# HGRN2 and dilated attention: gating with z moved behind a step's last level, and first matmuls that do not wait for constants

## What was changed

In the HGRN phase, TensorE waits for the constants (ones, gain, level masks, sequence table) only behind its first six eighths, and VectorE only ahead of its first level product. GpSimd multiplies the output of step n-1 by z behind the last level of step n. SyncE waits only for that output before it loads step n+1, and stores the gated output and loads z at the end of its step, behind the unit stores. In the attention phase, TensorE no longer waits for `gain_set`, and ScalarE waits for it behind its first two weight conversions.

```diff
--- before.py
+++ after.py
@@ -777,7 +777,6 @@
             pe.matmul(ss_ps[:, 0:width(n)], ones_i[:, :], sq[:, 0:width(n)], start=True, stop=True).then_inc(s["ss_done"], 1)
 
         def tensor_program(pe):
-            pe.wait_ge(const_in, 64)
             done = 0
 
             def fill(count):
@@ -790,6 +789,7 @@
                 gap = SAMPLE_FILL if sample(n) else PROMPT_FILL
                 if n == 0:
                     fill(gap[0])
+                    pe.wait_ge(const_in, 64)
                     level_product(pe, n, 0)
                 else:
                     level_product(pe, n, 0)
@@ -957,7 +957,6 @@
             dve.memset(ones[:, :], 1.0).then_inc(s["ones_set"], 1)
             dve.memset(state[:, 0, :], 0.0).then_inc(s["ones_set"], 1)
             dve.wait_ge(s["ones_set"], 2)
-            dve.wait_ge(const_in, 64)
             for n in range(STEPS):
                 w, L = width(n), levels(n)
                 sums_of_logs(dve, n)
@@ -977,6 +976,8 @@
                                       seq[:, :].unsqueeze(2).broadcast_to([NS, SB, P]), ALU.mult).then_inc(s["vseq_done"], 1)
                 else:
                     dve.tensor_tensor(q_in[:, 0:w], q_neg(n), e_b[:, 0:w], ALU.mult).then_inc(s["qin_done"], 1)
+                if n == 0:
+                    dve.wait_ge(const_in, 64)
                 for r in range(1, L + 1):
                     scaled_queries(dve, n, r)
                     take_level(dve, n, r - 1)
@@ -1000,8 +1001,6 @@
                 pool.wait_ge(s["l_done"], before(n, 8, 4) + r - 1)
             pool.tensor_tensor(out, k, d, ALU.mult).then_inc(s["xk_done"], 1)
 
-        GATED_AT = 3
-
         def gate_outputs(pool, n):
             w = width(n)
             pool.wait_ge(s["out_done"], n + 1)
@@ -1026,8 +1025,8 @@
                     if (n, r) in halves_at:
                         weights_low(pool, *halves_at[n, r])
                         load_weights(pool, *next_half(*halves_at[n, r]))
-                    if n and r == GATED_AT:
-                        gate_outputs(pool, n - 1)
+                if n:
+                    gate_outputs(pool, n - 1)
             gate_outputs(pool, STEPS - 1)
 
 
@@ -1065,9 +1064,7 @@
             for n in range(STEPS):
                 h = head_of(n)
                 if n:
-                    sp.wait_ge(s["gated"], n)
-                    sp.dma_start(dr["o_b"][head_of(n - 1)][:, cols(n - 1)], o_out[:, 0:width(n - 1)]).then_inc(o_stored, 16)
-                    load_z(sp, n)
+                    sp.wait_ge(s["out_done"], n)
                     if n + 1 < STEPS:
                         load_step(sp, n + 1)
                     if part_of(n - 1) == 3:
@@ -1081,6 +1078,10 @@
                 for r in range(levels(n) + 1):
                     for unit in units_at.get((n, r), ()):
                         store_unit(sp, unit)
+                if n:
+                    sp.wait_ge(s["gated"], n)
+                    sp.dma_start(dr["o_b"][head_of(n - 1)][:, cols(n - 1)], o_out[:, 0:width(n - 1)]).then_inc(o_stored, 16)
+                    load_z(sp, n)
             for unit in units_at.get(None, ()):
                 store_unit(sp, unit)
             sp.wait_ge(s["gated"], STEPS)
@@ -1399,7 +1400,6 @@
                 sample_turn_output(pe, b)
 
         def tensor_program(pe):
-            pe.wait_ge(s["gain_set"], 2)
             for k8 in range(0, first_k(0)):
                 eighth(pe, k8)
                 if k8 % 8 == 7 and 8 < k8 <= 8 * 20 + 7:
@@ -1496,9 +1496,9 @@
 
         def scalar_program(act):
             act.preload_act_table_set("natural_log_exp_and_others")
-            act.wait_ge(s["gain_set"], 2)
             for half in range(2):
                 weights_high(act, 1, half)
+            act.wait_ge(s["gain_set"], 2)
             for unit in range(21):
                 if unit:
                     root(act, unit - 1)
```

## The computation

```python
h = rmsnorm(x) * (1 + scale) + shift
qa, ka, va, za, qb, fb, ib, zb, ga, gb = split(h @ w_in)
# branch A: 24 heads of 64, three groups (window, dilation) = (128,1), (512,4), (2048,16)
o_a = dilated_attention(rmsnorm(qa), rmsnorm(ka), va)          # joined by softmax denominators
branch_a = (o_a * silu(za)) @ w_ba
# branch B: HGRN2, 4 heads, key and value dim 128
f = lb + (1 - lb) * sigmoid(fb)
S_t = diag(f_t) S_{t-1} + outer(1 - f_t, i_t);  o_t = S_t^T silu(q_t)
o_b = rmsnorm(o_b, o_gain)
branch_b = (o_b * silu(zb)) @ w_bb
y = x + gate * ((sigmoid(ga) * branch_a + sigmoid(gb) * branch_b) @ w_o)
```

## Baseline

| what | value |
|---|---|
| median time | 3098.62 us |
| the profiled execution | 3103.42 us, span 3101.6 us, mean granted TensorE clock 0.963 |
| TensorE matmul busy | 2851.3 us (92%) |
| VectorE busy | 1133.5 us (37%) |
| ScalarE busy | 1018.7 us (33%) |
| GpSimd busy | 491.1 us (16%) |
| HGRN phase | from about 824 us to about 1469 us |
| attention phase | from about 1473.5 us |

### Its profile

One profiled execution on the slowest core, in us unless ns is written; L12 is line 12 of the kernel. 1 busy time (PEld: TensorE's weight loads), 2 busy tenths in 40 slices (PEclk: granted clock), 3 DMA queues, 4 the chain that ended last, 5 costly groups with the idle time before them and its releaser, 6 DMA issues. The chain is left out here.

```text
span 3101.6 us, 42511 instructions
## 1 busy us (share of the span) xinstructions
PE 2851.3 (92%) x16416; PEld 2534.8 (82%) x16416; DVE 1133.5 (37%) x2867; ACT 1018.7 (33%) x2118; POOL 491.1 (16%) x511
## 2 busy tenths in 40 slices
PE   4999999999899898998899999999999776589999
PEld 2788889999888888888888888888888544389999
DVE  4700001111365665655122334443443233533333
ACT  4511111111233333332345554454455333242111
POOL 2300000000133333232111111111111332140000
PEclk8999999999999999999999999999999778799999
DMA  6322221122222212222202122212322598463332
GB/s 215 101 81 64 70 109 66 67 73 69 92 76 71 94 61 91 72 88 77 64 29 60 57 57 78 85 49 72 92 69 59 183 365 308 144 219 122 118 118 72
DMA packets 264903, 314.56 MB, mean 101 GB/s; under 512 B 76416, under 2 KB 211648, under 8 KB 263424
## 3 DMA queue, kind: packets, MB, share of 16 engines
q1 hardware_dynamic: 246816, 248.59, 25.9%
q0 software_dynamic: 17888, 63.26, 5.7%
HBM read 213.39 MB, written 98.39 MB: 101 GB/s over the span
## 5 line engine op out<-in xcount | busy, mean ns | idle before, releaser
L1285 PE MATMUL attention_u<-h_hi,w_hi 128*128 128x424 f32 (+1 forms) x960 | 362.8, 378 | 10.2 <-DVE attention_ones_h L1649 10.2
L1286 PE MATMUL attention_u<-h_lo,w_hi 128*128 128x424 f32 (+1 forms) x960 | 341.0, 355 | 0.0
L1287 PE MATMUL attention_u<-h_hi,w_lo 128*128 128x424 f32 (+1 forms) x960 | 340.7, 355 | 0.0
L1899 POOL TENSOR_TENSOR attention_sq_lo<-attention_sq,attention_sq_hi 128x424 fp32r<-128x424 f32 (+1 forms) x120 | 133.2, 1110 | 834.8 <-ACT attention_sq_hi L1449 834.8
L674 PE MATMUL hgrn_u<-h_hi,w_hi 128*128 128x424 f32 (+1 forms) x640 | 252.9, 395 | 12.5 <-DMA hgrn_seq<-in_seq_s 12.5
L1285 PEld LDWEIGHTS attention_u<-h_hi,w_hi 128*128 128x128 f32 x960 | 181.6, 189 | 72.4 <-issue 58.1
L675 PE MATMUL hgrn_u<-h_lo,w_hi 128*128 128x424 f32 (+1 forms) x640 | 229.7, 359 | 0.0
L676 PE MATMUL hgrn_u<-h_hi,w_lo 128*128 128x424 f32 (+1 forms) x640 | 229.3, 358 | 0.0
L294 PE MATMUL project_acc<-h_hi,w_hi 128*128 128x424 f32 (+1 forms) x640 | 226.4, 354 | 0.0
L295 PE MATMUL project_acc<-h_lo,w_hi 128*128 128x424 f32 (+1 forms) x640 | 226.0, 353 | 0.0
L296 PE MATMUL project_acc<-h_hi,w_lo 128*128 128x424 f32 (+1 forms) x640 | 226.0, 353 | 0.0
(11 more groups left out here) (236 smaller groups left out, 5455.7 us busy)
## 6 DMA issues: line engine op xcount, KB each, us to landing
sample_k<-in_kT_c POOLq DMA_DIRECT2D x24, 1024.0 KB, 11.3
sample_v<-in_v_c POOLq DMA_DIRECT2D x24, 1024.0 KB, 10.1
scratch_values<-project_v_out SPq DMA_DIRECT2D x64, 256.0 KB, 2.0
scratch_gates<-hgrn_raw SPq DMA_DIRECT2D x64, 212.0 KB, 2.5
finish_gates<-scratch_gates SPq DMA_DIRECT2D x32, 424.0 KB, 3.5
scratch_sums<-attention_o_out SPq DMA_DIRECT2D x48, 264.0 KB, 2.7
attention_rows<-scratch_sums SPq DMA_DIRECT2D x64, 198.0 KB, 3.0
attention_v<-scratch_values SPq DMA_DIRECT2D x96, 128.0 KB, 2.6
```

Source lines behind the costliest of these rows:

```text
L1285: pe.matmul(bank, w_hi[kind][:, k, :], h_hi[:, k, c], start=(k == 0), stop=False)
L1286: pe.matmul(bank, w_hi[kind][:, k, :], h_lo[:, k, c], start=False, stop=False)
L1287: mm = pe.matmul(bank, w_lo[kind][:, k, :], h_hi[:, k, c], start=False, stop=(k == KD - 1))
```

## Expected

The prediction took TensorE, busy for 92% of the span, to bound the kernel. Its terms, 4.4 + 0 + 15 + 4 = 23 us, gave 3075 us, range 3062 to 3090 us.

## Timing with the edit

The edit saved 1.1% of the run time.

The kernel after takes 3066.71 us, the median of 4 runs (3060.09 to 3075.02), beside 3097.99 us for the kernel before; the ratio is 0.9892, 95% interval 0.9878 to 0.9907: 31.3 us faster. Run once more on another chip it took 3062.21 us beside 3102.74 us, ratio 0.9868 (0.9854 to 0.9883), so the size of the gain is known to about 10 us from the times alone. The traces place it more sharply.

What follows compares the result with a forecast made beforehand.

Steps and rivals of the forecast that it cites:

- Attention's start: Start of the attention phase: TensorE's first matmul, at 1477.94 while other engines begin at 1473.5, comes sooner; about 4.4 us gained.
- HGRN's start: Start of the HGRN phase: eighths begin at about 824 instead of 832.04, yet 0 us gained; perhaps 1 us of clock lost.
- The changes of head: Three head changes in HGRN: next step's load issued some 6 us sooner, removing TensorE's wait and clock loss; 5 us each, 15 us.
- Inside a head: HGRN steps within a head: SyncE stores raw units before the gating, shrinking ScalarE's 45.8 us and TensorE's 28.3 us waits; 4 us.
- The other side: HGRN's 20 steps: gating meets next products, later store delays VectorE's output, 1 us each; 3109 us; chance of slower 0.04.

## Afterwards

### Why the prediction was right in direction and range, and where its steps failed

The main cause of the gain is the load of the next HGRN step, which no longer stands behind the gated store: with that move alone the kernel took 3082.55 us beside 3104.84 us, 22.3 us less of the 31 to 41 us that the whole change gives. The second cause is the place of the gating on GpSimd: putting it back between the levels makes the steps of the HGRN phase longer by 12.1 us in all (10.5 us against a second profile). In time: with the gating between the levels the kernel took 3071.94 us, and with it behind the last level and the old waits for HGRN's constants, which are worth nothing, 3060.52 us in the same set. The forecast was 3075 us, in a range of 3062 to 3090 us; 3066.71 us was measured, and 3062.21 us in a second set on another chip.

**Attention's start: right.** The step counted 4.4 us, from a first matmul 4.39 us behind the rest of its phase. It now comes 0.03 us behind. With the later waits for constants alone, in both phases, the kernel was 2.4 us faster, ratio 0.9993 (0.9984 to 1.0002), which holds 4.4 us and also nothing; the trace is what shows the 4.4 us.

**HGRN's start: right.** The step counted 0 us for eighths that start 8 us sooner, since the turn of the keys needs GpSimd's first product and GpSimd first needs the weights. With the old waits put back into the kernel after, both on one chip, the times are 3060.40 and 3062.21 us and the phase lasts 605.9 us in both. TensorE's idle time moved: in the first profile to 3.28 us ahead of the first level and 5.09 us ahead of the turn of the keys, in the second to 2.54 and 3.62 us. The 1 us of clock that the step thought possible did show in the first step of the phase: 44.9 us for 44.15 us with the old waits, at a granted clock of 0.83 for 0.87.

**The changes of head: right mechanism, sized too small.** The step counted 5 us each, 15 us: TensorE's wait of 2.87 us for the late load, and its clock behind it. At the first change the load went out 5.3 us sooner behind the output (the step said some 6 us), and that wait is 0.17 us now. The six steps at the three changes took 174.0 us before and 152.4 us with the load ahead alone, 21.6 us less, and 149.0 us with the unit stores moved ahead of the gated store too. What was missed is a second stall in the same steps, of 5.02 us (5.02 and 4.36 us at the other two changes): the late load also put off the swap of the sample states and ran beside it (SyncE waited 6.2 us for the stored states, 3.7 us with the load ahead alone), the raw units could only be stored behind that swap, and ScalarE stood 11.64 us for a raw buffer, 7.02 us with the load ahead alone. The clock went with it: the granted clock was 0.92, 0.91 and 0.96 in the three steps behind a change of head, and is 1.00, 0.97 and 1.00.

**Inside a head: wrong cause, and too small.** The step counted 4 us, since SyncE would store raw units sooner, so that ScalarE's 45.8 us of waits for these stores would shrink and TensorE's waits with them. ScalarE's waits did go, to none, but TensorE did not depend on them there. With SyncE in its new order and the gating still behind level 3 they are gone too, and yet the steps inside a head took 34.7, 33.2 and 33.8 us, the same as with the load ahead alone (34.9, 33.3 and 33.8 us before). So that order gives nothing inside a head; the 3.5 us that it gives lie at the changes of head. With the gating behind the last level the steps took 33.5, 32.4 and 32.9 us. The prediction put no gain on the move of the gating and priced it only as a possible loss.

The gating (1.29 us) between the levels cost TensorE time in two ways. In the second step of each head, 1.2 us each, it ran on GpSimd ahead of the scaled keys that TensorE's level product needed: TensorE stood 1.36 us for them, and VectorE's product of queries was no longer than without it (1.43 and 1.49 us). In the third and fourth steps, 0.8 and 0.9 us each, it made one run without a pause of three GpSimd products, and VectorE's product of queries, usually 0.42 us, lasted 3.37 to 3.39 us, until all three were done; TensorE waited 0.55 to 1.10 us for it, and the keys had been ready. The same product's longest of 124 went from 3.39 us to 2.16 us:

VectorE's scaled queries (min/median/max in ns), first with the gating at level 3 and all else as after, then after:

```profile
L902 DVE TENSOR_TENSOR hgrn_x<-hgrn_stream,hgrn_d x124: 176/424/3389, 843.7 to 1431.9; 128x256 f32<-128x256 f32 x112, 128x32 f32<-128x32 f32 x12
```

```profile
L902 DVE TENSOR_TENSOR hgrn_x<-hgrn_stream,hgrn_d x124: 176/424/2160, 847.4 to 1424.4; 128x256 f32<-128x256 f32 x112, 128x32 f32<-128x32 f32 x12
```

The row of the kernel before already had the maximum of 3390 ns beside a median of 424 ns; it was in the trace, and the prediction did not price it. The Trainium skill, SBUF — State Buffer, "SBUF: two separate sides", has VectorE (with two operands in SBUF) and a GpSimd operation that reads SBUF lock one shared pair of ports, the loser blocked in full. That one is blocked in full, the trace agrees: 3.37 us for 0.42 us. That page of the Trainium skill also gives the pair to whichever starts first. Here the VectorE record starts 0.43 us before the first GpSimd product and is the one that waits, but it starts 0.17 us behind GpSimd's issue of a weight load (0.58 us), which stands right ahead of that product. With such an issue and no product right behind it the same VectorE product lasted 0.41 us. So the records do not settle which of the two was first.

**The other side.** The strongest way to a slower kernel had the gating meet the next step's first products and the later store hold up the next output, 1 us a step. Neither shows: from the second step on every step is as long as before or shorter.

**The sum.** 4.4 + 0 + 15 + 4 = 23 us was forecast. The second profile has 4.4 us at attention's start and an HGRN phase of 605.9 us for 643.6 us, 42 us in all, some 24 of them at the changes of head and 13 inside the heads; the times give 31 us on one chip and 41 us (3102.74 - 3062.21) on the other. What takes 10 us back in the first set is not settled. In its profile the unchanged projection was 5 us longer and the unchanged rest 6 us longer; in the second profile they were 0.3 and 1.4 us longer.

### What to carry to other kernels

On an engine that issues transfers in order, ask of each issue what its own data needs, and put a load that others wait for ahead of a store that waits for somebody; what stands behind it (here the states and the raw buffers) comes early too, and that second effect was larger than the first (5.02 us of waiting beside 2.87 us). An operation on an engine with spare time is not free: what stands behind it on that engine comes later (1.36 us of waiting for keys here), and a GpSimd operation between two others can hold up a VectorE product beside them (3.37 us for 0.42 us). Put it behind the last product that TensorE waits for, and look for operations whose maximum is far above their median. Moving work ahead of a wait gains only if what follows the work doesn't wait for something else, so follow the chain one product further before counting.

### What the runs showed of the hardware that was not expected

- One VectorE product of 128x256 float32 took 0.42 us alone and 3.37 us while three GpSimd products ran one behind the other (0.74, 1.29 and 0.72 us): it did not get in between them. Where two such products stood 0.12 us apart, it ended 0.29 us behind the first and took 1.46 us; where they followed without a pause, it took 2.16 us and ended 0.29 us behind the second. VectorE's busy time over the kernel fell from 1133.5 to 1112.6 us with no work removed, and was 1129.0 us with the gating back at level 3.
- A store of 8 states took 6.2, 5.9 and 5.7 us until the next issue behind its wait, with three loads of 256 KB issued in the 2 us ahead of it, and 3.7 to 3.8 us with these loads issued 11 us ahead. In the kernel after, where the loads also stand right ahead, it took 4.9, 4.1 and 6.3 us. What makes it vary so is open.
- In the first set the kernel after varied more from run to run than the kernel before: 3060.09 to 3075.02 us beside 3096.01 to 3099.31 us. In the second it did not: 3056.68 to 3063.20 us beside 3098.24 to 3105.20 us. The unchanged projection ended between 824.2 and 829.2 us in the profiles. No run tells why.
